# Input projection of the latent tokens by seven block products instead of eight, in two passes over the weights

## The chip, the cores and the metric

One core of one Trainium2 chip runs one launch. The metric is device time in microseconds (us), the median over several executions. Five engines work beside each other, each through its own instructions in order: TensorE (PE in the rows; its weight loads are PEld), VectorE (DVE), ScalarE (ACT), GpSimd (POOL) and SyncE (SP), which issues most of the DMAs.

## The reference, cut

One layer over 256 context tokens and 2048 latent tokens of width 1024. Both groups go through one wide input projection, here in fp32:

```python
h = rmsnorm(x, rms_g) * (1 + scale) + shift
q, k, v, z_a, glu, z_b, gates = jnp.split(h @ w_in + b_in, PROJ_SPLITS, axis=-1)
y_a = attend(q, k, v) * jax.nn.silu(z_a)
y_b = conv_branch(glu, dw_w, dw_b, ln_g, ln_b) * jax.nn.silu(z_b)
g_a, g_b = jnp.split(jax.nn.sigmoid(gates), 2, axis=-1)
m = g_a * (y_a @ w_proj_a) + g_b * (y_b @ w_proj_b)
return x + gate * (m @ w_out), k, v
```

`w_in` has 1024 rows and 5632 columns, 44 blocks of 128: 4 of q, 4 of k, 4 of v, 4 of z_a, 8 of glu (4 of values, 4 of gates), 4 of z_b, 16 of g. The convolution in `conv_branch` has 31 taps per channel over the sequence of `a * sigmoid(b)`. Latent tokens attend to a window on a 32 x 64 grid and to cached context; context tokens to context.

## The kernel before

Every fp32 operand of a matrix product is split in a high and a low half (fp32r), and a product is three matmuls: high by high, high by low, low by high.

The tokens lie in SBUF, already normalized and turned (`h_hi`, `h_lo`), in four chunks of 512 latent tokens and one of 256 context tokens. `block_list` gives the order of the 44 column blocks, `unit_list` that of the units: a unit is one block by one chunk, eight steps over k of three matmuls (L825 to L827), 24 matmuls of 512 columns (256 for context). A unit of v is the other way round, 128 tokens by 256 columns (L820 to L822), since the attention wants values by tokens. So each block of weights is loaded once (`load_w`, 512 KB in one of two buffers `w_raw`), rounded on ScalarE (`high`, L488), its rest taken on VectorE (`low`, L606), and used by all five chunks one after the other. Four PSUM banks take turns; a unit is evicted to a staging tile by ScalarE (`evict`, L516 to L533) or VectorE (L702 to L732, for v, the low halves of q and k, and the glu product) and stored to HBM.

The glu products of a channel block fill `glu_out` (all 2304 tokens with their padding). The convolution runs on VectorE in three spans of 773 tokens for each of four channel blocks, 31 taps each (L763 the first, L766 the rest), summed in SBUF (`conv_acc`). A tap stands behind every unit, four at a time (`CONV_QUOTA`), from the first glu blocks to the end of the projection.

Gate columns of the residual gate (`gate_products`, L677 and L680, from a load `w_gate` of 1 MB) are summed on VectorE and finished by one small matmul (L918) among the first blocks.

Around it: at the start the tokens are loaded, normalized and turned by transposes (L801), with the first units of three blocks between them. At the end `first_scores` puts the first score products of the attention between the last units, and `turn_probs` (L1235, transposes of the exponents) begins the attention behind the last unit. GpSimd makes the attention's bias tables meanwhile (L1436, L1442).

## Time and profile before

| | |
|---|---|
| median of 3 runs | 1853.76 us (1852.98 to 1853.89) |
| span of the profiled execution | 1852.1 us |
| TensorE busy | 1822.2 us, 98% of the span |
| VectorE busy | 1009.6 us, 55% |
| ScalarE busy | 543.2 us, 29% |
| GpSimd busy | 142.8 us, 8% |
| first transposed exponents of the attention (L1235) | 1149.74 us after the span's start |

The profiled execution's own time is not given apart from its span; the span lies 1.66 us below the median of the runs. The table is read from the busiest engine down: the share of busy time says which engine can set the end, the list of waits says where it stood still, and the start times of one line's instructions, taken inside one stage, say what one unit costs there. The mean duration of a matmul's row is longer than its share of the engine's time, since the next one begins before it ends.

### The profile page before, as it was taken

To read this page: it belongs to the slowest core of one execution; us is meant where nothing else is said; L and a number is where in the kernel's file an instruction comes from. 1 tells how busy PE (TensorE), PEld (TensorE's weight loads), DVE (VectorE), ACT (ScalarE), POOL (GpSimd) and SP (SyncE) were. 2 spreads that over 40 slices of the span, in tenths; PEclk is the share of its full clock that TensorE was granted. 3 is DMA by queue.
4 is the path that set the end of the run, shared out by engine and by line. 5 is a ranking of instruction groups with operands and counts; after the bars stand their busy time and mean duration, and the time that the engine had idled before them with its cause. 6 is when DMAs were issued, how large, how long until landed. Compare 5 with 4: busy or idle time off the path is not lost.

```text
span 1852.1 us, 27347 instructions
## 1 busy us (share of the span) xinstructions
PE 1822.2 (98%) x10747; PEld 1558.5 (84%) x10747; DVE 1009.6 (55%) x1706; ACT 543.2 (29%) x1065; POOL 142.8 (8%) x216
## 2 busy tenths in 40 slices
PE   6999999999999999999999999999999999999998
PEld 3888899988888888888888888888988888888887
DVE  3644512121098438825970796777777655654444
ACT  3731101021111111211111113667778322322221
POOL 0100000000000000000000003423323100000000
PEclk9999999999999999999999999999999999999999
DMA  9535523133033212211220143987884767653321
GB/s 322 172 117 149 142 64 129 62 130 120 9 77 91 65 35 77 83 40 49 78 80 29 60 141 111 214 227 188 198 175 126 246 212 243 193 182 148 143 96 57
DMA packets 209946, 235.10 MB, mean 127 GB/s; under 512 B 48043, under 2 KB 156955, under 8 KB 206619
## 3 DMA queue, kind: packets, MB, share of 16 engines
q1 hardware_dynamic: 208456, 225.11, 40.0%
q10 hardware_dynamic: 1363, 8.24, 2.0%
q8 instruction: 86, 1.41, 0.3%
q14 instruction: 41, 0.34, 0.1%
HBM read 152.52 MB, written 80.78 MB: 126 GB/s over the span
## 4 chain that ended last, share of the span: by engine, by line
PE 96%; ACT 1%; issue 1%; SPq 1%; DVE 1%; DMA 1%; ACTq 0%; POOLq 0%; DVEq 0%; POOL 0%
PE banks L825 18%; PE banks L826 18%; PE banks L827 18%; PE banks L1269 5%; PE banks L1820 4%; PE banks L1819 4%; PE banks L1821 4%; PE banks L1782 3%; PE banks L1784 3%; PE banks L1783 3%; PE banks L1235 2%; PE banks L820 2%; PE banks L822 2%; PE banks L821 2%; PE banks L1241 2%; PE banks L1210 1%
## 5 line engine op out<-in xcount | busy, mean ns | idle before, releaser
L825 PE MATMUL banks<-h_hi,w_hi 128*128 128x512 f32 (+1 forms) x1600 | 592.9, 371 | 1.1 <-DVE h_lo L631 1.1
L826 PE MATMUL banks<-h_lo,w_hi 128*128 128x512 f32 (+1 forms) x1600 | 588.9, 368 | 0.0
L827 PE MATMUL banks<-h_hi,w_lo 128*128 128x512 f32 (+1 forms) x1600 | 588.9, 368 | 0.0
L766 DVE SCALAR_TENSOR_TENSOR conv_acc<-glu_out,taps,conv_acc 128x773 f32<-128x773 f32 x360 | 371.1, 1031 | 12.3
L825 PEld LDWEIGHTS banks<-h_hi,w_hi 128*128 128x128 f32 x1600 | 301.6, 189 | 57.2 <-DVE h_lo L631 4.0
L827 PEld LDWEIGHTS banks<-h_hi,w_lo 128*128 128x128 f32 x1600 | 301.5, 188 | 50.6
L826 PEld LDWEIGHTS banks<-h_lo,w_hi 128*128 128x128 f32 x1600 | 301.7, 189 | 49.0
L533 ACT ACTIVATE out_stage<-banks,param_cols 128x512 f32<-128x512 f32 (+1 forms) x120 | 77.2, 647 | 439.6 <-PE banks L827 439.4
L1376 ACT ACTIVATE probs<-scores,stat 128x640 f32<-128x640 f32 (+2 forms) x128 | 106.7, 833 | 51.2 <-DVE stat L1303 49.6
L1782 PE MATMUL banks<-y_hi,wp_hi 128*128 128x512 f32 (+1 forms) x320 | 119.2, 373 | 1.5 <-DVE y_lo L1991 1.5
L1784 PE MATMUL banks<-y_hi,wp_lo 128*128 128x512 f32 (+1 forms) x320 | 117.7, 368 | 0.0
L1783 PE MATMUL banks<-y_lo,wp_hi 128*128 128x512 f32 (+1 forms) x320 | 117.5, 367 | 0.0
L1820 PE MATMUL banks<-wo_lo,mo_hi 128*128 128x512 f32 (+1 forms) x296 | 114.3, 386 | 0.0
L1819 PE MATMUL banks<-wo_hi,mo_hi 128*128 128x512 f32 (+1 forms) x296 | 114.1, 386 | 0.0
L1821 PE MATMUL banks<-wo_hi,mo_lo 128*128 128x512 f32 (+1 forms) x296 | 113.9, 385 | 0.0
L1303 DVE CUSTOM_DVE_ANT_0 scores<-banks,bias 128x640 f32<-128x640 f32 (+2 forms) x128 | 105.4, 824 | 10.7 <-PE banks L1213 9.7
L732 DVE SCALAR_TENSOR_TENSOR glu_out<-banks,param_cols,h_f 128x512 f32<-128x512 f32 (+1 forms) x20 | 14.0, 698 | 174.5 <-PE banks L827 174.5
L606 DVE SCALAR_TENSOR_TENSOR w_lo<-w_raw,w_hi 128x1024 fp32r<-128x1024 f32 x44 | 53.2, 1221 | 102.1 <-ACT w_hi L488 102.1
L1317 DVE COPY probs_t<-banks 96x256 f32<-96x256 f32 (+3 forms) x128 | 62.3, 487 | 72.0 <-PE banks L1235 72.0
L1422 POOL MEMSET bias<- 128x256 f32 x18 | 4.7, 313 | 1049.0 <-PE banks L827 1031.9
L820 PE MATMUL banks<-w_hi,h_hi 128*128 128x256 f32 x288 | 81.7, 284 | 0.0
L822 PE MATMUL banks<-w_hi,h_lo 128*128 128x256 f32 x288 | 81.5, 283 | 0.0
(166 smaller groups left out, 2489.5 us busy)
## 6 DMA issues: line engine op xcount, KB each, us to landing
w_raw<-in_w_in SPq DMA_DIRECT2D x44, 512.0 KB, 3.9
proj<-out_stage SPq DMA_DIRECT2D x80, 256.0 KB, 2.0
gates_in<-proj SPq DMA_DIRECT2D x64, 256.0 KB, 3.0
q_split<-q_rows SPq DMA_DIRECT2D x8, 1152.0 KB, 5.5
w_ada<-in_w_ada SPq DMA_DIRECT2D x8, 1024.0 KB, 10.9
x_out<-in_x_sample SPq DMA_DIRECT2D x16, 512.0 KB, 3.4
out_y_sample<-x_out SPq DMA_DIRECT2D x15, 512.0 KB, 2.6
k_hi<-k_hi_rows SPq DMA_DIRECT2D x10, 640.0 KB, 8.5
```

What stands on the lines that cost most here:

```text
L766: op = dve.scalar_tensor_tensor(dst, src, tap, dst, ALU.mult, ALU.add)
L820: pe.matmul(out, h_hi[e][:, k, tok], w_hi[:, pair, k], start=first, stop=False)
L822: op = pe.matmul(out, h_lo[e][:, k, tok], w_hi[:, pair, k], start=False, stop=last)
L825: pe.matmul(out, w_hi[:, s, k], h_hi[c][:, k], start=first, stop=False)
L826: pe.matmul(out, w_hi[:, s, k], h_lo[c][:, k], start=False, stop=False)
L827: op = pe.matmul(out, w_lo[:, s, k], h_hi[c][:, k], start=False, stop=last)
L1782: pe.matmul(out, wp_hi[:, o, kk], y_hi[c][:, kk], start=(k == 0), stop=False)
L1783: pe.matmul(out, wp_hi[:, o, kk], y_lo[c][:, kk], start=False, stop=False)
L1784: last = pe.matmul(out, wp_lo[:, o, kk], y_hi[c][:, kk], start=False, stop=(k == 3))
L1819: pe.matmul(out, mo_hi[c][:, k, tok:tok + P], wo_hi[h][:, j, k], start=(k == 0), stop=False)
L1820: pe.matmul(out, mo_hi[c][:, k, tok:tok + P], wo_lo[h][:, j, k], start=False, stop=False)
L1821: last = pe.matmul(out, mo_lo[c][:, k, tok:tok + P], wo_hi[h][:, j, k], start=False, stop=(k == KC - 1))
```

## The change

The latent part of the projection is computed in 2 x 2 blocks: a pair of column blocks (256 columns, B in two halves over k and two over columns) by two chunks of 512 tokens (A in two halves over tokens and two over k). Instead of eight block products there are seven (the scheme of Strassen in Winograd's form): P1, P2, P6, Q5, P7, P4, Q3, each 4 steps of k by 3 matmuls of 512 columns. Their factors are the blocks themselves or sums of them, S1 to S4 of tokens and T1 to T4 of weights. A pair with its two chunks is called a quad below, 84 matmuls.

- **Two passes.** `FIRST` has 20 pairs by tokens 0 to 1023, `SECOND` 22 pairs by tokens 1024 to 2047. Each pair's weights are loaded (1 MB, `load_pair`, one buffer `w_raw`), summed and split in each pass. Blocks 0 to 3 of g by the first two chunks remain eight plain `UNITS` at the start, before the first quad.
- **Context between.** The 256 context tokens go through all 44 blocks in plain units between the passes. Their weights are loaded again, block by block, in a ring of five buffers, three from block 37 on.
- **Sums.** GpSimd makes T1 to T4 (`weight_sums`, four sums of 128x512 for a quad) and the low halves of q and k (`key_low`); the token sums, 128x2048, once for each pass: three by GpSimd (`operand_sums`), one by VectorE (`third_sum`), rounded by ScalarE (`s_high`), with low halves by VectorE (`s_low`). ScalarE copies PSUM to staging in the middle of a quad's products (`first_part` to `fourth_part`), VectorE adds a bank to a staged part (`sum_11`, `sum_12`, `sum_22`), ScalarE applies bias and function (`finish_part`).
- **Banks.** P1, P6, P7 and P4 of a quad follow each other on one bank, summing on; Q5 and Q3 on another; P2 has bank 4. `product_order` lays P4 and Q3 of a quad between the first products of the next.
- **Values.** v is computed with columns on the partitions like the rest and turned by 64 transposes.
- **Convolution.** A tap now reads `glu_out` and sums in PSUM banks 5 to 7, 1009 tokens in the first pass and 1310 in the second (`tap`, L1470 the first, L1473 the rest), 8 taps in a usual quad of the first pass and 6 of the second. `conv_copy` (ScalarE) brings a finished block to SBUF.
- **Places.** The gate columns stand among quads 0 to 3 with one buffer `w_gate`; `first_scores` stands behind Q3 of the last quad and waits for the eighth `conv_copy`; `turn_probs` begins behind P4 of the last quad. The attention and what follows are the same but for buffer places.

```diff
+FACTORS = {"P1": ("A11", "B11"), "P2": ("A12", "B21"), "P6": ("S2", "T2"), "Q5": ("S1", "T1"), "P7": ("S3", "T3"),
+           "P4": ("A22", "T4"), "Q3": ("S4", "B22")}
...
+def product_order():
+
+    order = []
+    for first, end in ((0, NQ1), (NQ1, LAST_A)):
+        for q in range(first, end):
+            order += [("P1", q), ("P2", q)]
+            order += [("P4", q - 1)] if q > first else []
+            order += [("P6", q)]
+            order += [("Q3", q - 1)] if q > first else []
+            order += [("Q5", q), ("P7", q)]
+        if end == NQ1:
+            order += [("P4", q), ("Q3", q)]
+    a, b = LAST_A, LAST_B
+    order += [("P1", a), ("P2", a), ("P4", a - 1), ("Q3", a - 1), ("P1", b), ("P2", b)]
+    return order + [(n, q) for n in ("P6", "Q5", "P7", "Q3", "P4") for q in (a, b)]
...
+    def load_pair(sp, q):
+
+        if q == NQ1:
+            sp.wait_ge(mm, CU0 + BLOCK_UNIT[35] + 1)
+        elif q:
+            sp.wait_ge(w_lod, 4 * q)
...
+            pool.tensor_tensor(t1, b11, b12, ALU.add).then_inc(w_t, 1)
+            pool.wait_ge(w_t, 4 * q + 1)
+            pool.tensor_tensor(t2, t1, b22, ALU.add).then_inc(w_t, 1)
...
+            pool.tensor_tensor(t3, b12, b22, ALU.add).then_inc(w_t, 1)
...
+            pool.tensor_tensor(t4, t2, b21, ALU.add).then_inc(w_t, 1)
...
+        def second_part(q):
+            kind, cols = cols_of(q)
+            wait_c_free(act, q, "C12")
+            act.wait_ge(mm, MM_AT["P6", q])
+            act.activation(slot_ap(q, "C12"), banks[:, q % 2], ACT.Identity, bias=bias_of(kind, cols[1]), scale=-1.0).then_inc(copied, 1)
...
+        def sum_11(q):
+            dve.wait_ge(mm, MM_AT["P2", q])
+            dve.wait_ge(copied, ACT_AT["s1", q])
+            dve.tensor_tensor(slot_ap(q, "C11"), Z, slot_ap(q, "C11"), ALU.add).then_inc(summed, 1)
...
+        def product(name, q, start):
+            a, b = OP_AT[FACTORS[name][0]], W_AT[FACTORS[name][1]]
+            w = buf(q)
+            out = banks[:, {"P1": q % 2, "P6": q % 2, "P7": q % 2, "P4": q % 2, "Q5": 2 + q % 2, "Q3": 2 + q % 2, "P2": 4}[name]]
+            order = tile_order if PAIRS[q][0] == "q" else lambda ap: ap
+            pe.wait_ge(w_lod, 4 * q + GROUP_OF[name])
+            for k in range(H):
+                hi, lo = order(a_hi[a][:, k]), order(a_lo[a][:, k])
+                for j, (x, y) in enumerate(((w_hi, hi), (w_hi, lo), (w_lo, hi))):
+                    op = pe.matmul(out, x[w][:, b, k], y, start=(start and k == j == 0), stop=(k == H - 1 and j == 2),
+                                   skip_group_check=not start)
+            op.then_inc(mm, 1)
...
+        def p6(q):
+            if q == 0 or q == NQ1:
+                pe.wait_ge(s_lod, 2 + 8 * (q == NQ1))
+            pe.wait_ge(copied, ACT_AT["s1", q])
+            product("P6", q, False)
```

Three places show how the instructions stand. The first is VectorE in the middle of the projection: before, the first glu products (`glu_out`), the low halves of weights (`w_lo`) and the taps of the convolution, nineteen and eleven in a row.

```order
L606 SCALAR_TENSOR_TENSOR w_lo<-w_raw,w_hi 128x1024
L732 SCALAR_TENSOR_TENSOR glu_out<-banks,param_cols,h_f_64 128x512 x4
L732 SCALAR_TENSOR_TENSOR glu_out<-banks,param_cols,h_f_64 128x256
L606 SCALAR_TENSOR_TENSOR w_lo<-w_raw,w_hi 128x1024 x2
L763 TENSOR_SCALAR conv_acc<-glu_out,taps,param_cols 128x773
L766 SCALAR_TENSOR_TENSOR conv_acc<-glu_out,taps,conv_acc 128x773 x19
L606 SCALAR_TENSOR_TENSOR w_lo<-w_raw,w_hi 128x1024
L766 SCALAR_TENSOR_TENSOR conv_acc<-glu_out,taps,conv_acc 128x773 x11
```

After, one quad of the first pass on VectorE: the low halves of the next pair in four groups (`t_raw` holds the weight sums), the three sums (`out_stage` with a bank) and eight taps in groups of one to three.

```order
L1399 SCALAR_TENSOR_TENSOR w_lo_85<-w_raw,w_hi_83 128x1024
L1425 TENSOR_TENSOR out_stage<-banks,out_stage 128x512
L1473 SCALAR_TENSOR_TENSOR banks<-glu_out,taps,banks 128x1009 x2
L1399 SCALAR_TENSOR_TENSOR w_lo_85<-t_raw_87,w_hi_83 128x1024 x2
L1473 SCALAR_TENSOR_TENSOR banks<-glu_out,taps,banks 128x1009
L1430 TENSOR_TENSOR out_stage<-banks,out_stage 128x512
L1399 SCALAR_TENSOR_TENSOR w_lo_85<-w_raw,w_hi_83 128x512
L1473 SCALAR_TENSOR_TENSOR banks<-glu_out,taps,banks 128x1009 x3
L1435 TENSOR_TENSOR out_stage<-banks,out_stage 128x512
L1473 SCALAR_TENSOR_TENSOR banks<-glu_out,taps,banks 128x1009 x2
```

Taps that stood in long rows now stand between sums, each of which waits for a product, and the low halves that a coming product waits for. The second place is ScalarE at the start of the first pass, after the change: the last plain units' evictions (L1057), the roundings of the token sums (`a_hi` from `s_raw`), then the first copy of quad 0 (L1103), which P6 of quad 0 waits for.

```order
L1057 ACTIVATE out_stage<-banks,param_cols 128x512 x4
L1097 ACTIVATE a_hi_51<-s_raw_67 128x2048
L1097 ACTIVATE a_hi_52<-s_raw_68 128x2048
L1097 ACTIVATE a_hi_53<-s_raw_69 128x2048
L1057 ACTIVATE out_stage<-banks,param_cols 128x512
L1097 ACTIVATE a_hi_54<-s_raw_70 128x2048
L1103 ACTIVATE out_stage<-banks,param_cols 128x512
L1083 ACTIVATE w_hi_84<-w_raw 128x1024
```

Before, there was no such sum, and ScalarE went from evictions and modulation straight to the next units. The third place is ScalarE at the hand-over to the attention. Before, the first exponents (`probs`) stood ahead of the last two evictions:

```order
L533 ACTIVATE out_stage<-banks,param_cols 128x256
L1376 ACT_TABLE_LOAD
L1376 ACTIVATE probs,exp_sums<-scores,stat 128x544
L1376 ACTIVATE probs,exp_sums<-scores,stat 128x640
L533 ACT_TABLE_LOAD
L533 ACTIVATE out_stage<-banks,param_cols 128x256 x2
L1386 ACTIVATE probs_t<-banks 128x384
```

After, the copies of the last two quads, four finishing steps and the eighth copy of the convolution (`conv_out`) stand ahead of them:

```order
L1115 ACTIVATE out_stage<-banks,param_cols 128x512 x2
L1143 ACTIVATE out_stage<-out_stage 128x512 x4
L1159 ACTIVATE conv_out<-banks 128x1310
L2444 ACT_TABLE_LOAD
L2444 ACTIVATE probs,exp_sums<-scores,stat 128x544
L2444 ACTIVATE probs,exp_sums<-scores,stat 128x640
L1121 ACT_TABLE_LOAD
L1121 ACTIVATE out_stage<-banks,param_cols 128x512 x2
L2454 ACTIVATE probs_t<-banks 128x384
```

The exponents moved behind the convolution's last copy, and the two last copies of the quads (L1121) behind the exponents.

## Rows read from the trace of the kernel before

**Rows 1.** The page's first and fourth parts: busy us, share, instructions; chain by engine.

```profile
span 1852.1 us, 27347 instructions
...
PE 1822.2 (98%) x10747; PEld 1558.5 (84%) x10747; DVE 1009.6 (55%) x1706; ACT 543.2 (29%) x1065; POOL 142.8 (8%) x216
...
PE 96%; ACT 1%; issue 1%; SPq 1%; DVE 1%; DMA 1%; ACTq 0%; POOLq 0%; DVEq 0%; POOL 0%
```

**Rows 2.** TensorE's list of waits: us in total, times, longest.

```profile
PE banks L853 <- DMA tap_rows<-in_dw_w: 8.1, 1, 8.1
```

**Rows 3.** ScalarE's timeline at a block's end: start us, us, what.

```profile
721.40 0.69 ACT L533 ACTIVATE out_stage<-banks,param_cols 128x512 f32<-128x512 f32 x1 [4.75 <-PE banks L827]
726.84 0.69 ACT L533 ACTIVATE out_stage<-banks,param_cols 128x512 f32<-128x512 f32 x1 [4.75 <-PE banks L827]
729.71 0.48 ACT L533 ACTIVATE out_stage<-banks,param_cols 128x256 f32<-128x256 f32 x1 [2.18 <-PE banks L827]
```

**Rows 4.** A window of the front: its length, busy us, granted clock, DMA.

```profile
core 0: us, PE busy (x) PEld busy (x) DVE busy (x) ACT busy (x) POOL busy (x), PEclk, DMA share, GB/s
...
600.00:1000.00 400.00, 400.00 (x1946) 338.87 (x1945) 233.38 (x232) 63.86 (x88) 0.00 (x0) 1.00 0.19 63
```

**Rows 5.** TensorE's timeline at the start: eight transposes between products.

```profile
76.94 1.04 PE L801 MATMUL banks<-ident,x_rows 128*128 128x128 f32 x8
77.73 0.47 PE L825 MATMUL banks<-h_hi,w_hi 128*128 128x512 f32 x1
```

**Rows 6.** Groups by form, VectorE and ScalarE: busy us, mean ns of one.

```profile
L766 DVE SCALAR_TENSOR_TENSOR conv_acc<-glu_out,taps,conv_acc 128x773 f32<-128x773 f32 x360 | 371.1, 1031 | 12.3
...
L606 DVE SCALAR_TENSOR_TENSOR w_lo<-w_raw,w_hi 128x1024 fp32r<-128x1024 f32 x44 | 53.2, 1221 | 102.1 <-ACT w_hi L488 102.1
...
L1303 DVE CUSTOM_DVE_ANT_0 scores<-banks,bias 128x640 f32<-128x640 f32 x64 | 52.1, 814 | 1.4 <-PE banks L1213 1.2
...
L488 ACT ACTIVATE w_hi<-w_raw 128x1024 fp32r<-128x1024 f32 x44 | 46.1, 1052 | 105.1 <-PE banks L822 97.3 <-PE banks L827 6.1 <-DMA w_raw<-in_w_in 1.7
...
L1303 DVE CUSTOM_DVE_ANT_0 scores<-banks,bias 128x768 f32<-128x768 f32 x32 | 30.4, 950 | 0.1
...
L2079 DVE TENSOR_TENSOR banks<-banks,gate_rows 128x512 f32<-128x512 f32 x35 | 24.5, 700 | 97.4 <-PE banks L1821 97.4
...
L732 DVE SCALAR_TENSOR_TENSOR glu_out<-banks,param_cols,h_f 128x512 f32<-128x512 f32 x16 | 12.0, 751 | 154.5 <-PE banks L827 154.5
```

**Rows 7.** Groups by form on GpSimd, in the same columns.

```profile
L1436 POOL TENSOR_TENSOR bias_cols<-col_mask,bias_window 128x512 f32<-128x512 f32 x8 | 10.3, 1293 | 0.0
...
L1442 POOL TENSOR_TENSOR bias<-bias_cols,row_mask 128x512 f32<-128x512 f32 x8 | 8.4, 1050 | 0.0
```

**Rows 8.** Timelines of GpSimd and VectorE where both work.

```profile
1129.10 5.30 POOL L1436 TENSOR_TENSOR bias_cols<-col_mask,bias_window 128x384 f32<-128x384 f32 x3 [2.83 <-DMA col_mask<-in_col_mask]
...
1131.74 1.84 DVE L766 SCALAR_TENSOR_TENSOR conv_acc<-glu_out,taps,conv_acc 128x773 f32<-128x773 f32 x1
...
1161.25 3.02 POOL L1436 TENSOR_TENSOR bias_cols<-col_mask,bias_window 128x384 f32<-128x384 f32 x3
...
1161.98 0.81 DVE L1303 CUSTOM_DVE_ANT_0 scores<-banks,bias 128x640 f32<-128x640 f32 x1
```

**Rows 9.** DMA issues, median us to landing; a gate's steps; a window under two loads.

```profile
w_gate<-in_w_ada SPq DMA_DIRECT2D x4, 1024.0 KB, 6.2
...
139.64 5.62 DVE L680 SCALAR_TENSOR_TENSOR gate_acc<-w_gate,silu_c,gate_acc 128x256 f32<-128x256 f32 x14
...
131.00:132.00 1.00, 1.00 (x6) 0.84 (x5) 0.00 (x0) 0.16 (x1) 0.00 (x0) 1.00 1.12 334
```

**Rows 10.** TensorE's timeline where the attention begins.

```profile
1149.74 0.38 PE L1235 MATMUL banks<-ident,probs 128*96 128x128 f32 x2
...
1151.78 0.40 PE L1211 MATMUL banks<-k_lo,q_split 128*128 128x512 f32 x1
1152.01 0.28 PE L1212 MATMUL banks<-k_hi,q_split 128*128 128x256 f32 x1
```

2196 lines of the change are left out of this document (1534 added, 662 removed).

## Prediction

> **What bounds the kernel now.** I read the page's first part, then its chain of waits: TensorE is busy for 98% of the span and 96% of the chain that ended last is its work [rows 1]. So I looked only for what shortens TensorE's row of work and for new waits on it. The list of what TensorE waited for is short, and its longest entry is a load of taps at the very start, 8.1 us [rows 2]. From 600 to 1000 us TensorE is busy all 400.00 us [rows 4]. VectorE is busy 55% of the time and ScalarE 29% [rows 1]: there is room for work moved onto them, but it is not endless.
>
> The price of a matmul is read from the evictions. Inside a block they follow each other 5.44 us apart with 512 columns (721.40, 726.84) and 2.87 us with 256 (729.71) [rows 3]. With 24 matmuls in a unit that is 226.7 and 119.6 ns each; the mean durations of single rows are pipelined and longer, so I don't use them. The granted clock there is 1.00, the 2.4 GHz level [rows 4].
>
> **TensorE's work.** Before, 40 blocks x 4 chunks are 160 units x 5.44 = 870.4 us, and the latent values 32 units x 2.87 = 91.8, together 962.2. After, 8 plain units remain (43.5) and there are 42 quads: 22 pairs of blocks in two token halves, less the two pairs that the units do in the first half. A quad is 7 products x 12 matmuls x 226.7 ns = 19.04 us, where the plain way would take 96 matmuls, 21.76. 42 x 19.04 = 799.8, so 843.3: **118.9 less**. The context units are the same (44 x 2.87 before as after). New are 64 transposes of values; eight transposes at 76.94 let the next product start 0.79 us later [rows 5], so 64 take 6.3. Small turns of context values add an estimated 0.7. TensorE's row of work gets shorter by 118.9 - 7.0 = **111.9 us**.
>
> **Does VectorE follow?** In a quad it makes three low halves of 128x1024 (1.22 each) and one of half the size (0.7, as the rows of 512): 4.4; three sums of a PSUM bank with a staged tile (0.70, as the row with a PSUM input and output): 2.1 [rows 6]; glu products, on average 0.3; and taps. A tap now writes 128x1009 in PSUM. No row has that size. Rows with a PSUM input go up by 0.136 us from 640 to 768 elements (0.814 to 0.950), 1.06 ns an element, and 512 take 0.751 [rows 6]: 0.751 + 497 x 1.06 = 1.28, with a gap 1.30. Eight of them are 10.4. Sum 17.2 of 19.04. In the second pass 6 taps of 1310 elements, 0.751 + 798 x 1.06 = 1.60, with a gap 1.62, are 9.7, and the sum is 16.5. It fits, with 1.8 to 2.5 us to spare; the sums and low halves are placed so that TensorE asks for them 5 us or more later, which covers an order that isn't ideal. The old taps, 360 of 1.03 us, were in the same way hidden. ScalarE makes 3 x 1.05 + 0.6 of high halves and seven steps of 0.69 [rows 3, 6], about 8.5 of 19.04.
>
> **GpSimd beside VectorE** is the risk. The quad's four weight sums (128x512) cost it 1.05 to 1.29 each by its rows of that size [rows 7], about 4.8 a quad, double in a q or k quad. While three GpSimd sums ran from 1129.10 (5.30 us, against 3.02 for the same three at 1161.25), a tap with both inputs in SBUF took 1.84 in place of its mean of 1.03. The scores, with one input in PSUM, took 0.81 beside GpSimd at 1161.98, as their mean is 0.814 [rows 6 to 8]. So the new taps should not be touched, and of VectorE's steps only the low halves are. The low halves take only 4.4 us of 19, so I let one or two of the four sums meet one; at 1.2 us each that is 0 to 2.4 a quad. I take 1, and VectorE stays below 19.04.
>
> The Trainium skill ("SBUF — State Buffer", section "Who interferes with whom") says the same of the pair: a VectorE instruction with two inputs in SBUF contends with a GpSimd instruction that reads SBUF, and one with at most one such input doesn't. The trace agrees (1.84 against 1.03, and 0.81 against 0.814). By the same section the pair is an exclusive lock for a whole instruction, which speaks against the low halves: held back by all four sums, VectorE's quad would be 17.2 + 4.8 = 22.0, the end that the third rival reaches in its own way.
>
> **New waits on TensorE.** None of these stands in the trace of before, so each is bounded by zero from below, and from above by the rows it is made of.
> - Start of pass 1. The operand sums of 128x2048 on GpSimd and VectorE and four roundings of that size on ScalarE (two of 1.05 each) stand between the last units and product P6 of quad 0. The third sum and the last GpSimd sum wait for the seventh unit, and on ScalarE the roundings stand ahead of quad 0's first copy, which P6 waits for. GpSimd's sum of 128x2048 is worth four of 512, 4.2 to 5.2. That gives some 4.7 + 3.8 behind unit 7, against unit 8, P1 and P2 (5.44 x 2), then P7 behind a late second copy: 0 to 10, I take **5**.
> - Gate columns. A gate's load of 1 MB takes 6.2, 14 of its 16 VectorE steps 5.62 [rows 9], in one buffer, between the first quads. The matmul of a gate can wait for the chain: 0 to 8, I take **4**.
> - Context stage. 44 x 2.87 = 126 us in which all weights are loaded again (22 MB) beside stores and next operands, about 35 MB or 278 GB/s. With w_raw and w_gate in flight the queues moved 334 GB/s [rows 9], so it fits with a sixth to spare. VectorE has in the first blocks 4.2 us a block (lows, sums, two left-over taps) against 2.87, three blocks late; the ring falls to three slots at the end: 0 to 40 if loads set the pace, I take **6.5**.
> - Start of pass 2. Pair 21's load follows the last context unit, lands some 8 us into quad 20 and stands on ScalarE ahead of copies: 0 to 9, I take **4.5**.
> - Hand-over. The first scores wait for the eighth convolution copy, which stands on ScalarE behind the last sum and finish: 0.65 + 0.65 + 1.4, about 2.8; the first turned exponents wait for c21, 0.7. Before, the first turned exponents stood at 1149.74 right behind the last product [rows 10], so this wait is new. 0 to 5, I take **3.5**.
>
> Together 23.5 (0 to 72). The attention and tail code are the same: 1852.1 - 1149.74 = 702.4 from the first transposed exponents on.
>
> **Sum.** Span 1852.1 - 111.9 + 23.5 = 1763.7. The profiled execution's span is 1.66 below the median of the runs (1853.76), so the time is 1763.7 + 1.7 = **1765.4 us**, 4.8% less.
>
> **Rivals.**
> 1. All waits are covered: 1765.4 - 23.5 = 1741.9, and between the two lie covers that I have judged too small. For it: the loops on the other engines have spare time before these places. Against: the edges are serial chains over four engines. 0.12.
> 2. VectorE sets the quads. Its 17.2, with waits for its own inputs in order and the low halves held up, becomes 19.5 to 20.5. 42 x 0.46 = 19 to 42 x 1.46 = 61: 1784 to 1826. For it: spare time is only a tenth and the taps wait in one order with sums that come at fixed products. Against: deadlines of 5 us. 0.15.
> 3. Slower. GpSimd's sums and VectorE exclude each other in full, taps too: 17.2 + 4.8 = 22.0 in pass 1 and 16.5 + 4.8 = 21.3 in pass 2, 20 x 2.96 + 22 x 2.26 = 109 more: 1765 + 109 = 1874. It decides from a mean quad of 21.1 us on (1765 + 42 x 2.1 = 1853). For it: 1.84 against 1.03. Against: 0.81 beside GpSimd. 0.05.
> 4. Loads set the pace of the context stage: up to 40 in place of 6.5, 1799. For it: 278 GB/s wanted of 334 seen. Against: that was reached with two loads only. 0.06.
> 5. The change doesn't do what it says: the q pairs read their tokens in runs of 16, and if those matmuls ran at half speed, 4 quads x 19 = 76 more, 1841. The attention reads its keys out of a grid in short runs too, and there 512 columns take 0.23 us (1151.78 to 1152.01) [rows 10], which is full speed. 0.02.
>
> **How the numbers follow.** My forecast has 0.60, the rivals 0.12, 0.15, 0.05, 0.06 and 0.02. The range from 1741 to 1802 takes in the forecast, the first rival, the lower half of the second and the fourth: 0.60 + 0.12 + 0.07 + 0.06 = 0.85; the ends of the single waits, 72 in all, are not all reached at once. A measurement of this kernel can tell about 0.2% (3.7 us) from no change. Faster by more: all but the third rival and a little of the others, 0.94; within it 0.01; slower 0.05.
>
> **What would show it.** In the trace of after, P1 of one quad to P1 of the next should stand 19.04 us apart in the middle of both passes, with VectorE below 95% busy there; taps of 1009 should take 1.2 to 1.35 and 1310 1.5 to 1.7, beside GpSimd too; TensorE's list of waits should name the copies of quads 0 and 20, the gates and the eighth convolution copy, for 23 us in all beyond the first 60. I am wrong if quads are longer in the middle of a pass, if the low halves take far over 1.2 us, if context blocks stand over 3.1 us apart, or if the attention is longer than 702.4.

## The result

The changed kernel takes **1843.11 us** (median of 4 runs, 1836.84 to 1844.10); the kernel before took 1853.54 beside it. The ratio is 0.9935, with a 95% interval of 0.9920 to 0.9951: 0.65% faster, where I had forecast 1765.4 us and 4.8%. The time lies 41 us above the end of my range. The profiled execution, the longest of the four, took 1844.10 with a span of 1842.3, so 78.6 us more than the forecast span of 1763.7 are to be found.

The page of after, its first part and the row of TensorE's clock (the columns are those of [rows 1]):

```profile
span 1842.3 us, 27352 instructions
...
PE 1746.7 (95%) x9931; PEld 1469.4 (80%) x9931; DVE 1259.5 (68%) x1768; ACT 829.0 (45%) x1435; POOL 492.6 (27%) x438
...
PEclk9988999999999999999999999999999999999999
```

TensorE is busy 75.5 us less than before [rows 1], where I had taken 111.9 off its work, and idle for 95.6 us of the span. The clock's row is not full everywhere. Windows of the trace say where to look: the middle of a pass is as forecast, and the projection as a whole isn't. Those of after, first two stretches of usual quads, then the whole of it from 90 us to the attention (columns: window and length, busy us and instructions of each engine, granted clock, DMA share, GB/s):

```profile
395.20:433.28 38.08, 38.08 (x169) 31.53 (x168) 34.26 (x34) 19.00 (x25) 11.98 (x8) 1.00 0.38 118
...
990.61:1047.70 57.09, 57.09 (x253) 47.30 (x252) 44.85 (x40) 23.59 (x31) 16.38 (x12) 1.00 0.25 88
...
90.00:1141.00 1051.00, 986.17 (x4778) 825.47 (x4777) 777.32 (x750) 472.52 (x645) 348.24 (x243) 0.97 0.44 132
```

In the first, P1 of quads 14, 15 and 16 stand at 395.20, 414.24 and 433.28: 19.04 us each, TensorE without a gap, VectorE 17.13 of 19.04. In the second (quads 35 to 37, the second pass) VectorE needs 14.95. From 90 to 1141 TensorE stands still for 64.8 us; in the same part of the kernel before, from 90 to 1149, it was busy all 1059.00 us at a clock of 1.00. What it waits for from 60 to 1145 us, longest sum first (columns: us in total, times, longest):

```profile
PE banks L1927 <- DVE cw_lo L1505: 12.8, 6, 7.9
PE banks L1872 <- DVE gate_acc L1491: 8.5, 4, 4.6
PE banks L1863 <- DVE out_stage L1425: 7.8, 2, 3.9
PE banks L1792 <- ACT out_stage L1109: 7.7, 4, 2.7
PE banks L2276 <- DMA k_lo<-k_lo_rows: 7.1, 1, 7.1
PE banks L1792 <- issue: 5.2, 3, 4.4
PE banks L1792 <- DVE a_lo L1419: 5.0, 1, 5.0
PE banks L1947 <- DVE ctx_stage_r L1527: 3.0, 1, 3.0
```

L1927 are the context products, L1872 the gate matmuls, L1863 the turns of v, L1792 the products of quads (behind ScalarE's second copy L1109 it is P7), L2276 the first scores. Of the three waits marked "issue", for which the profile names no cause, the longest, 4.4 us, is P7 of quad 20. None of these waits stood in the kernel before.

**The clock.** Behind the longer waits the granted clock is at 0.50, 1.2 GHz instead of 2.4. Windows of after, the same columns:

```profile
100.00:107.00 7.00, 5.82 (x14) 4.59 (x15) 7.00 (x5) 2.97 (x4) 1.53 (x1) 0.51 0.51 164
...
322.00:328.50 6.50, 5.76 (x16) 4.74 (x17) 5.84 (x6) 3.75 (x5) 3.60 (x3) 0.50 0.00 1
...
636.00:642.50 6.50, 3.07 (x14) 3.10 (x15) 6.50 (x4) 0.00 (x0) 2.20 (x1) 0.50 0.03 10
...
701.00:707.50 6.50, 4.96 (x12) 3.97 (x13) 2.84 (x3) 1.96 (x3) 0.00 (x0) 0.50 0.36 119
```

They lie behind, and partly in, the waits of P6 of quad 0, of the first v turn, of a context product and of P7 of quad 20. A product that takes 2.72 us takes 5.2 to 5.3 there. There are 12 such stretches between 90 and 1141 us, 64.9 us in all; TensorE worked in 48.9 us of them, and half of that, **24.4 us**, is lost. My sum had no such term.

The kernel before has one such stretch too, ahead of the part that I had read. At its start TensorE waited 8.05 us until 11.70 [rows 2], then 3.43, 0.73 and 1.36 us until 24.43, and this window of before stands behind these waits:

```profile
23.80:27.10 3.30, 2.67 (x16) 0.59 (x16) 2.86 (x5) 1.15 (x2) 0.00 (x0) 0.50 1.14 326
```

By stretches of the program, from the starts of P1 in the trace of after and of the best version (x11_all, below). "Above the products" is the time less 2.72 (19.04 / 7) for each product; for the context stage it is TensorE's waits and the clock's loss there (from 520 to 687 us in after). The four products of the gates themselves, an estimated 4.7 us (four times 20.22 - 19.04, quad 2 of x11_all), are in the first row; the kernel before makes them too.

| stretch | forecast above the products | after | x11_all |
|---|---|---|---|
| quads 0 to 3 (start, gates) | 9.0 | 28.7 | 7.4 |
| q and k quads (4 to 6, 21 to 23) | 0 | 4.7 | 4.8 |
| v quads and the two behind (9 to 12, 26 to 29) | 6.3 | 21.4 | 9.1 |
| quads 13, 17, 33 | 0 | 10.2 | 0 |
| context stage | 6.5 | 25.5 | 14.9 |
| quad 20 | 4.5 | 7.1 | 0 |
| quad 40 to the first turned exponents | 3.5 | 11.0 | 5.0 |
| attention and tail, against 702.4 | 0 | -0.5 | 6.4 |
| sum | 29.8 | 108.1 | 47.6 |

108.1 - 29.8 = 78.3 of the 78.6 us.

**What holds VectorE up.** At the start and in the context stage VectorE's steps with two inputs in SBUF and GpSimd's token sums follow each other instead of running side by side. Timeline of after, VectorE and then GpSimd (start, duration, engine, line):

```profile
77.33 5.63 DVE L1399 SCALAR_TENSOR_TENSOR w_lo<-w_raw,w_hi 128x1024 fp32r<-128x1024 f32 x1
...
85.75 6.70 DVE L1409 TENSOR_TENSOR s_raw<-h_f,h_f 128x2048 f32<-128x2048 f32 x1
...
628.24 5.61 DVE L1409 TENSOR_TENSOR s_raw<-h_f,h_f 128x1024 f32<-128x1024 f32 x1
633.77 5.51 DVE L1505 SCALAR_TENSOR_TENSOR cw_lo<-cw_raw,cw_hi 128x1024 fp32r<-128x1024 f32 x1
639.21 1.21 DVE L1409 TENSOR_TENSOR s_raw<-h_f,h_f 128x1024 f32<-128x1024 f32 x1
```

```profile
76.94 4.93 POOL L972 TENSOR_TENSOR s_raw<-s_raw,h_f 128x2048 f32<-128x2048 f32 x1
...
85.41 4.90 POOL L976 TENSOR_TENSOR s_raw<-h_f,s_raw 128x2048 f32<-128x2048 f32 x1 [3.53 <-PE banks L1722]
...
627.32 5.45 POOL L972 TENSOR_TENSOR s_raw<-s_raw,h_f 128x2048 f32<-128x2048 f32 x1
632.84 5.36 POOL L976 TENSOR_TENSOR s_raw<-h_f,s_raw 128x2048 f32<-128x2048 f32 x1
```

A low half of 1.22 takes 5.5 to 5.6, and ends 1.1 us, about its own length, behind the end of GpSimd's sum (632.84 + 5.36 = 638.20; the half at 633.77 ends at 639.28). The context product at 639.43 had waited 7.85 for it. It goes the other way too: beside 14 gate steps of VectorE one GpSimd sum of 128x512 takes 7.27 in place of the 1.3 it needs alone:

```profile
129.85 7.27 POOL L954 TENSOR_TENSOR t_raw<-w_raw 128x512 f32<-128x512 f32 x1
...
129.86 0.59 DVE L1488 TENSOR_SCALAR gate_acc<-w_gate,silu_c 128x256 f32<-128x256 f32 x2
130.38 5.62 DVE L1491 SCALAR_TENSOR_TENSOR gate_acc<-w_gate,silu_c,gate_acc 128x256 f32<-128x256 f32 x14
```

The Trainium skill ("SBUF — State Buffer", section "Who interferes with whom") says that the ports shared by the two engines are an exclusive lock and that the order of issue decides who is blocked. The rows at 77 and 633 agree: GpSimd came first (76.94, 632.84), and VectorE's step was done only behind its sum. At 130 the sum and the first gate step start 0.01 us apart, so the profile can't say which came first.

### The profile page after: what moved, and what is told of

It is laid out like the page before. It is cut to its first block, busy times and chain, and to the rows that moved or that the text cites. A ratio compares the mean times of both kernels' runs of the same rounds, so it can differ in the third digit from the quotient of the medians.

```text
span 1842.3 us, 27352 instructions
## 1 busy us (share of the span) xinstructions
PE 1746.7 (95%) x9931; PEld 1469.4 (80%) x9931; DVE 1259.5 (68%) x1768; ACT 829.0 (45%) x1435; POOL 492.6 (27%) x438
## 4 chain that ended last, share of the span: by engine, by line
PE 73%; DVE 9%; DMA 6%; issue 6%; ACT 3%; SPq 2%; POOL 1%; DVEq 0%; ACTq 0%; POOLq 0%
PE banks L1792 29%; PE banks L2335 5%; PE banks L2887 4%; PE banks L2888 4%; PE banks L2889 4%; PE banks L2850 4%; PE banks L2852 3%; PE banks L2851 3%; DMA w_raw<-in_w_in 3%; PE banks L2301 2%; DVE banks L1473 2%; PE banks L2307 2%; DVE w_lo L1399 2%; PE banks L1927 2%; PE banks L1928 2%
## 5 line engine op out<-in xcount | busy, mean ns | idle before, releaser
L1792 PE MATMUL banks<-a_hi,w_hi 128*128 128x512 f32 x1176 | 469.8, 399 | 18.6 <-ACT out_stage L1109 7.7
L1792 PE MATMUL banks<-a_lo,w_hi 128*128 128x512 f32 x1176 | 465.5, 396 | 0.0
L1792 PE MATMUL banks<-a_hi,w_lo 128*128 128x512 f32 x1176 | 465.3, 396 | 0.0
L1473 DVE SCALAR_TENSOR_TENSOR banks<-glu_out,taps,banks 128x1009 f32<-128x1009 f32 (+1 forms) x240 | 342.0, 1425 | 4.0
L1792 PEld LDWEIGHTS banks<-a_hi,w_hi 128*128 128x128 f32 x1176 | 225.2, 191 | 74.1 <-ACT out_stage L1109 11.0
L1792 PEld LDWEIGHTS banks<-a_hi,w_lo 128*128 128x128 f32 x1176 | 224.7, 191 | 49.5
L1792 PEld LDWEIGHTS banks<-a_lo,w_hi 128*128 128x128 f32 x1176 | 225.3, 192 | 47.4
L1399 DVE SCALAR_TENSOR_TENSOR w_lo<-t_raw,w_hi 128x1024 fp32r<-128x1024 f32 x84 | 114.3, 1394 | 22.0 <-POOL t_raw L958 14.4
L1927 PE MATMUL banks<-hc_hi,cw_hi 128*128 128x256 f32 x352 | 103.4, 294 | 15.2 <-DVE cw_lo L1505 12.8
L1083 ACT ACTIVATE w_hi<-t_raw 128x1024 fp32r<-128x1024 f32 x84 | 88.5, 1055 | 62.0 <-POOL t_raw L951 44.4
```

The costliest lines, as they stand in the source:

```text
L1083: act.activation(w_hi[b][:, a:e], src, ACT.Copy, scale=scale).then_inc(w_hid, 1)
L1399: dve.scalar_tensor_tensor(w_lo[b][:, a:e], src, scale, w_hi[b][:, a:e].bitcast(F32), ALU.mult, ALU.subtract).then_inc(w_lod, 1)
L1473: op = dve.scalar_tensor_tensor(dst, src, by, dst, ALU.mult, ALU.add)
L1792: op = pe.matmul(out, x[w][:, b, k], y, start=(start and k == j == 0), stop=(k == H - 1 and j == 2), skip_group_check=not start)
L1927: pe.matmul(out, cw_hi[s][:, k], hc_hi[:, k], start=(k == 0), stop=False)
```

## The experiments

The times are medians; the ratio is against the kernel before on the same chip. Executions of the changed kernel lie 7.3 us apart (1836.84 to 1844.10), those of the kernel before 0.9, and quads 10, 17 and 27 differ by 2 to 4 us between traces without an edit near them. So a gain of a few us is read from the stretch that was edited, and not from the time alone.

**x1_gate_psum.** The gate sums go to PSUM bank 5 (`ps_gacc`), all but the last step, so VectorE's gate steps have one input there.

```diff
...
-                        op = dve.scalar_tensor_tensor(gacc[:, e], wgate[:, kc], by, gacc[:, e], ALU.mult, ALU.add)
+                        dst = gacc if kc == KC - 1 else ps_gacc
+                        op = dve.scalar_tensor_tensor(dst[:, e], wgate[:, kc], by, ps_gacc[:, e], ALU.mult, ALU.add)
```

> The residual gate's column sums are kept in a PSUM bank instead of SBUF (only the last of eight steps writes SBUF), nothing else is changed. Theory (VectorE instructions with two inputs in SBUF and GpSimd sums shut each other out, so the rows of 16 gate steps hold GpSimd's weight sums T3 of quad 2, 7.27 us, and two sums in turn stretch the third row of gate steps to 9.84): T3 falls to about 1.3 us, the third row of gate steps to about 5.6 to 6.2, the wait of P7 in quad 1 for its second copy (2.14) goes, quads 1 to 3 (32.16, 21.31, 23.77 us) lose 3 to 8 us together, 1835 to 1840 us in all. Rival (the length of the chain load, 16 steps, matmul alone sets these quads): T3 short as well, but quads 1 to 3 unchanged within 1 us, 1843.

1837.01 us, 0.9901 to 0.9934. Quads 1 to 3 take 29.77, 20.22 and 20.22 in place of 32.16, 21.31 and 23.77, 7.0 us less, and the wait of P7 of quad 1 is gone. GpSimd's sum that took 7.27 beside the gate steps now takes 1.30:

```profile
129.48 1.30 POOL L955 TENSOR_TENSOR t_raw<-w_raw 128x512 f32<-128x512 f32 x1
```

The theory holds. One gate wait of 4.8 us stays: the lock was part of the gates' price, their order (x11) the other.

**x2_ctx_sums.** The second pass's token sums all on VectorE (`second_sums`), in halves of 128x1024 between the context blocks; `operand_sums` of GpSimd falls away, and the roundings and low halves of the sums begin one block later.

```diff
-        operand_sums(1)
...
-                if n in (26, 27):
-                    third_sum(1, slice(2 * (n - 26), 2 * (n - 26) + 2))
...
+                if 25 <= n < 33:
+                    second_sums(n - 25)
...
```

> The four token sums of the second pass are all made by VectorE in halves of 128x1024, one for each context block 25 to 32, where before GpSimd made three of 128x2048 and VectorE one. Theory (GpSimd's sums of 5.4 us each held VectorE's low halves of the context weights back for their whole length, and TensorE waited 7.85 us and then ran at 0.5 of its clock): the wait of 7.85 at 639 and the stretch of 0.5 behind it go, context blocks 25 to 40 follow each other 2.9 us apart, the context stage is 10 to 12 us shorter, 1831 to 1834 us. Rival (the ring of weight buffers or the loads set the pace there): the wait stays over 5 us, 1840 to 1846.

1831.66 us, 0.9864 to 0.9897. VectorE does more work and is done sooner. Its timeline, with the same two operations that took 5.61 and 5.51 in after:

```profile
630.94 1.23 DVE L1518 SCALAR_TENSOR_TENSOR cw_lo<-cw_raw,cw_hi 128x1024 fp32r<-128x1024 f32 x1 [0.52 <-ACT cw_hi L1163]
632.08 1.22 DVE L1422 TENSOR_TENSOR s_raw<-h_f,h_f 128x1024 f32<-128x1024 f32 x1
```

The wait of 7.85 and the stretch at 0.50 behind it are gone, and from P1 of quad 19 to P1 of quad 20 it takes 181.62 in place of 191.47. The lock was the cause of that wait.

**x4_conv_early.** The convolution's copy on ScalarE stands ahead of the first copy and of the next pair's rounding, which waits for a load.

```diff
+            for j in range(8):
+                if conv_due[j][0] == q - 1 and j != 3:
+                    conv_copy(j)
             first_part(q)
             if prepare:
                 high(q + 1, 0)
-            for j in range(8):
-                if conv_due[j][0] == q - 1 and j != 3:
-                    conv_copy(j)
```

> ScalarE copies a finished convolution block out of PSUM ahead of the first copy of the quad, instead of behind the rounding that waits for the next weights. Theory (the first tap of the next block waits for that copy, 7.9 us in quad 16, VectorE then comes late with the low halves, the single weight buffer is loaded late, and P7 of the next quad waits 2.67 and 2.21 us for its second copy): VectorE's wait falls under 4 us, the waits of P7 in quads 17 and 33 (24.18 and 23.03 us) go, both come down to 19 to 20, 1833 to 1837 us. Rival (table loads on ScalarE, 1.28 us each, four in quad 17, are the cause): VectorE's wait falls, but quads 17 and 33 stay over 22, 1842 to 1844.

1823.52 us, 0.9823 to 0.9852: the largest single gain, 19.6 us, and more than expected. In after the copy came late and VectorE stood still for it:

```profile
456.98 1.06 ACT L1083 ACTIVATE w_hi<-w_raw 128x1024 fp32r<-128x1024 f32 x1 [0.99 <-DMA w_raw<-in_w_in]
457.95 0.99 ACT L1159 ACTIVATE conv_out<-banks 128x1009 f32<-128x1009 f32 x1
```

```profile
459.05 1.33 DVE L1470 TENSOR_SCALAR banks<-glu_out,taps,param_cols 128x1009 f32<-128x1009 f32 x1 [7.93 <-ACT conv_out L1159]
```

After the move quads 13, 17 and 33 take 19.04, where the rival had 17 and 33 stay over 22, and the v quads too are shorter, 23.82 and 20.84 in place of 28.33 and 26.47. There the delay had gone through SyncE's queue: the load of pair 11 stands behind a store of values, which waits for copies that were late with VectorE; it is issued at 306.19 in place of 312.85.

**x3_sum_first.** In the v quads VectorE's sum, which the turn waits for, goes ahead of the next pair's low half.

```diff
             taps_at(q, 0)
+            if PAIRS[q][0] == "v":
+                sum_11(q)
             if prepare:
...
-            sum_11(q)
+            if PAIRS[q][0] != "v":
+                sum_11(q)
```

> Alone on the changed kernel: in the two v quads of each pass VectorE's sum of C11 stands ahead of the low half that waits for the next pair's weights. Theory (the turns of values wait 3.90 and 3.87 us for that sum because it stands behind the low half, whose rounding waits for a load): both waits fall under 1 us and quads 10 and 27 (28.33 and 26.47) to 21 to 24, 8 to 12 us less in all, 1831 to 1836. Rival (VectorE is late there as a whole, since the taps came late behind the convolution's copy): the waits fall by less than half, 1838 to 1843.

1842.09 us, 0.9921 to 0.9952: nothing gained that can be told from no change, as the rival had it. The list of waits from 300 to 335 us:

```profile
PE banks L1866 <- ACT out_stage L1150: 5.4, 1, 5.4
```

The turn now waits for ScalarE's value copy, which stands behind a rounding that waits for the same late load. In the first pass the wait only changed its name. In the second it is 2.7 us in place of 3.87, still for VectorE's sum, and quad 27 takes 23.73; traces without this edit have 24.18 to 26.47 there, so that isn't told from no change either.

**x5_scores_last.** The first scores and their exponents stand behind product P4 of the last quads.

```diff
...
-        first_scores()
         p4(a)
         p4(b)
+        first_scores()
```

> The attention's first scores stand behind P4 of the last two quads instead of ahead of them, and ScalarE's first exponents behind the last two copies. Theory (the first keys land only at 1131.2, 17 us behind their issue, and TensorE stands still for 7.09 us with two products left to do): the two P4 fill the wait, which falls to 1 to 3 us, the first turned exponents stand at about 1134 to 1136 in place of 1140.4, 1837 to 1839 us. Rival (the chain of scores, minimum and exponents, hidden by the P4 before, costs as much as is won): 1841 to 1844.

1839.40 us, 0.9908 to 0.9937. The wait for `k_lo` falls from 7.09 to 1.7 and the first turned exponents stand at 1130.00, 10.4 us earlier; from P1 of quad 40 to them it takes 47.94 in place of 54.51, so 6.6 us come from the edit. But from there on it takes 708.1 in place of 701.9: a new wait of 3.3 for `y_halves` follows, and 6.2 of the 6.6 are given back. So the rival is right: the edit is worth 0.4 us by itself, and the rest of the 3.7 in the time lies in quads that it doesn't touch.

**x6_fillers.** 20 matmuls whose result nobody reads stand ahead of gate matmul 1, so that TensorE is busy in place of waiting there.

```diff
+                for i in range(20):
+                    pe.matmul(banks[:, 6], a_hi[0][:, 0, 0:P], a_hi[0][:, 0], start=True, stop=True)
                 gate_matmul(1)
```

> Twenty products of 512 columns that nothing reads (4.5 us at full clock) are put on TensorE in quad 1 right ahead of the second gate column's matmul, which waits 4.58 us there; no wait is taken away. Theory (the granted clock falls to 0.5 because TensorE stood still, and what follows pays for it): the matmul's wait falls to 0 to 1 us, the stretch at 0.5 from 134.15 to 144.39 gets shorter by half or more, P7 of quad 1 takes 2.7 to 3.5 (plus its wait for the copy) in place of 4.86, and the four quads from quad 0 on are 2 to 5 us shorter though more is computed. Rival (the clock has nothing to do with the wait): the 0.5 stretch stays as long, and the quads are as long or up to 1 us longer.

1836.57 us, 0.9889 to 0.9922: half of the theory holds. The gate wait is gone and the stretch at 0.50 behind it is 3.4 us in place of 10.2, but P7 now waits 3.0 for its own copy, and quads 0 to 3 take 99.03 in place of 99.45, not 2 to 5 us less. What was saved at the start isn't visible in its quads, so where the rest of the 6.5 us came from isn't settled (the v quads are 4.7 us shorter in this trace, without an edit there).

**x7_start.** At the start GpSimd's last token sum waits for VectorE's, and two copies of ScalarE go ahead of roundings.

```diff
                 pool.wait_ge(mm, 7)
+                pool.wait_ge(s_dve, 1)
...
         s_high(0, 0)
+        evict_unit(7)
         s_high(0, 1)
+        first_part(0)
         s_high(0, 2)
-        evict_unit(7)
...
```

> At the start GpSimd's last token sum waits until VectorE has made its own, and on ScalarE the last unit's eviction and quad 0's first copy stand between the roundings of the token sums instead of behind them. Theory (VectorE's sum, 6.70 us for 2.3 us of work, was shut out by GpSimd's, and quad 0's first copy stood behind what waited for it): VectorE's sum takes 2.2 to 2.6, P6 of quad 0 waits 0 to 1.5 us in place of 5.04, the clock stays at full or falls less, and quad 0 takes 14 to 17 us in place of 22.21; the gates behind it gain at most as much: 1833 to 1839 us. Rival (the roundings and low halves of the sums are simply too much work there): quad 0 stays at 19 to 22.

1839.88 us, 0.9913 to 0.9942. VectorE's sum takes 2.28 in place of 6.70, and the wait of 5.04 at P6 of quad 0 is down to 0.3. A wait of 7.5 stands at P7 instead, and quad 0 is longer than before the edit, 23.91 against 22.21, outside the theory (14 to 17) and the rival (19 to 22): the wait moved from one product to the next. Quads 1 and 3 gain 4.2.

**x9_q_plain.** The q quads read their tokens in plain order. The kernel leaves out the order that the attention wants, so what it returns isn't the layer's.

```diff
-            order = tile_order if PAIRS[q][0] == "q" else lambda ap: ap
+            order = lambda ap: ap
```

> The q pairs read their tokens in plain order and not in runs of 16, so q comes out in another order of tokens. Theory (runs of 16 columns cost TensorE 5%): quads 4, 5, 21 and 22 (19.88, 20.12, 19.85, 20.12) and the start of the quads behind them (19.47) come to 19.04 to 19.1, 3 to 5 us in all. Rival (the q and k quads are long for GpSimd's extra low halves): they stay at 19.9 to 20.1.

1837.25 us in a single run. The four q quads take 19.04 and 19.05 in place of 19.85 to 20.12. A product whose moving operand is read in runs of 16 takes 2.87 us, not 2.72.

**x12_stalls.** Waits and nothing else: TensorE waits ahead of P7 of four usual quads (the last two lines) for tiny steps of GpSimd (the lines ahead of them).

```diff
+    stall_at = {15: 2, 25: 4, 31: 7, 36: 10}
...
+        if q in stall_at:
+            pool.wait_ge(mm, MM_AT["Q5", q])
+            for i in range(stall_at[q]):
+                pool.tensor_tensor(tmp[:, 2:4], rstd[:, 0:2], half[:, 0:2], ALU.pow).then_inc(stalled, 1)
...
+            if q in stall_at:
+                pe.wait_ge(stalled, stalls_by[q])
```

> The changed kernel with four pure waits of TensorE put in, each ahead of product P7 of a quad that takes 19.04 us: in quads 15, 25, 31 and 36 it waits for 2, 4, 7 and 10 tiny steps of GpSimd (128x2, about 0.8 us each by the rows of that shape) that start when Q5 of the same quad has ended, so for an estimated 1.7, 3.3, 5.7 and 8.1 us, 19 in all. Nothing else is near, and no other engine's work is later than before. Theory (the clock at 0.5 follows from the wait itself): behind the longer of these waits TensorE's products run at 0.5 of the clock for 3.4 to 6.8 us, which costs half of that, so those quads take 19.04 plus the wait plus 1.7 to 3.4, and the time is 1843 + 19 + 4 to 10, 1866 to 1872. Rival (the clock fell for another reason at those places, the start, the context stage or busy neighbours): the quads grow by the wait alone, the granted clock stays 1.00, and the time is 1860 to 1863.

1870.70 us, 1.0067 to 1.0106, inside the theory's 1866 to 1872. The waits became 1.61, 6.07, 5.45 and 7.76 us, 20.9 in all (in quad 25 GpSimd was still at a key's low half). The quads, 19.04 before, take 20.95, 27.48, 26.17 and 29.45, 27.9 us more. The windows of quad 15 (its wait and what follows) and behind the other three waits:

```profile
412.40:433.20 20.80, 19.19 (x85) 15.57 (x84) 17.65 (x18) 10.58 (x13) 7.36 (x6) 1.00 0.34 103
...
805.00:811.50 6.50, 4.46 (x11) 3.50 (x12) 2.23 (x2) 0.00 (x0) 4.38 (x5) 0.50 0.62 209
...
938.00:941.20 3.20, 2.97 (x7) 2.40 (x8) 0.00 (x0) 0.00 (x0) 2.72 (x3) 0.50 0.00 0
...
1045.40:1050.40 5.00, 5.00 (x12) 3.95 (x13) 0.00 (x0) 0.00 (x0) 2.54 (x2) 0.50 0.00 0
```

Twelve matmuls take 5.0 us behind the longest wait, 2.72 elsewhere. The clock fell behind three of four waits, with nothing else changed, and cost 2.3, 1.5 and 2.6 us on top of them (half of TensorE's busy time in those stretches): the wait itself brings it. Theory right, rival wrong. With the waits as they came, the rival would be at 1843 + 21 = 1864. The four executions lie between 1866.07 and 1873.85, and the one profiled is the shortest: outside the four quads its span is 5.9 us shorter than that of after, so the quads and windows decide more than the time. The length of a wait alone doesn't tell whether the clock falls: ahead of P7 of quad 33 TensorE waits 2.21 us in both traces, and a stretch at 0.50 begins there in after and none in x12.

**x8_all.** x1, x2, x4, x5 and x7 together, and, as the diff shows, the load of gate 0 sooner and that of pair 2 ahead of gate 1, the left-over taps one a block, quad 20's second copy ahead of its roundings.

```diff
...
+                load_gate(0)
...
+                load_pair(sp, 2)
                 load_gate(1)
...
-                    for j, k in rest[2 * n:2 * n + 2]:
+                    for j, k in rest[n:n + 1]:
...
+            if q == NQ1:
+                second_part(q)
             if prepare:
                 high(q + 1, 0)
```

> All together: gate sums in PSUM, second token sums on VectorE, convolution copies early, scores behind the last P4, the start's new order; and three more: the first gate's load ahead of the last two unit stores and pair 2's load ahead of the second gate's, the left-over taps one a context block instead of two, and quad 20's second copy ahead of the rounding that waits for pair 21's load. Theory (waits and the clock behind them are all that was lost, and they add up): the four tested gains add to some 37 us (6, 11, 20 less what overlaps, 4), the start 5 to 8, the rest 5 to 10: 1785 to 1800 us, with TensorE's waits from 60 us to the attention under 25 us in place of 64 and its clock at 0.5 for under 25 us in place of 65. Rival (the waits only move to the next edge): 1805 to 1825.

1792.52 us, 0.9652 to 0.9680, in the middle of the theory's 1785 to 1800. Up to the first turned exponents TensorE waits 28.7 us (the theory had under 25) and its clock is at 0.50 for 18.6. Quad 20 takes 13.63 (five products, no wait left), and in the context stage one long wait stays (6.5 us). The wait at the start is now P7 of quad 0, 7.5 us.

**x10_all.** x8, with quad 0's second copy ahead of the roundings, GpSimd's sums of pair 1 behind three low halves of VectorE, x3's order, and the z load of the attention earlier.

```diff
-            if q == NQ1:
+            if q in (0, NQ1):
                 second_part(q)
...
             elif q == 1:
                 pool.wait_ge(mm, 6)
+                pool.wait_ge(s_lod, 6)
```

> The kernel with all changes together, and four more: quad 0's second copy ahead of the rounding of pair 1; GpSimd's weight sums of pair 1 wait until three of the four token-sum low halves are made; in v quads the sum of C11 ahead of the low half that waits for the next weights; and the first z load ahead of the last stores. Theory (P7 of quad 0 waited 7.51 us because its copy stood on ScalarE behind a finish that waits for VectorE, which alternated with GpSimd's sums for 13.14 us in place of 9.2; the values' turns waited 1.98 for a sum that stood behind a late load; the attention's second wait of 1.80 was for z): the low halves of the token sums take 9.2 to 10.5 us, P7(0) waits under 1.5 us, no stretch at 0.5 lies between 90 and 120, quad 0 takes 13.7 to 16 us in place of 24.39, quad 10 21 to 22.5 in place of 24.93, 1773 to 1781 us. Rival (VectorE has too much to do before quad 1, so the wait moves to P1 or P6 of quad 1 or the gates): 1784 to 1791.

1795.58 us, 0.9670 to 0.9702, above the theory and above the rival's 1784 to 1791: the aim is reached, quad 0 takes 13.71 and has no wait, and nothing is gained. The list of waits names what was next, the gates, as the rival had it:

```profile
PE banks L1898 <- DVE gate_acc L1514: 9.3, 1, 9.3
```

P1 of quad 2 begins at 137.49; in x8 it was 137.62. The same list has 5.5 us for the load of `k_lo`, in x8 2.2; the earlier z load is the one edit near it.

**x11_all.** x10 with the gates about one quad later on every engine and the z load back. The diff shows TensorE's gate products and the wait of VectorE's gate steps.

```diff
...
-            if q == 1:
-                gate_matmul(0)
...
             q5(q)
-            if q == 1:
-                gate_matmul(1)
+            if q in (1, 2):
+                gate_matmul(q - 1)
...
-            if g:
-                dve.wait_ge(gmm_done, g)
             for kc in range(KC):
+                if g and kc == KC - 1:
+                    dve.wait_ge(gmm_done, g)
```

> The last combined version with all four gates about one quad later on every engine (VectorE's gate steps at the ends of quads 0 to 2, TensorE's gate products after Q5 of quads 1 and 2 and in quad 3, the pair loads ahead of the gate loads in SyncE's queue) and the z load back where it was. Theory (the gate wait of 9.27 us in quad 1 and the clock at 0.5 behind it are what the start still costs): quad 1 falls from 33.08 to 20 to 22 us, quads 0 to 3 from about 97 to 82 to 86, and the time is 1773 to 1782. Rival (the wait moves on to the next product that needs VectorE, ScalarE or a load, as it did in the two versions before): quads 0 to 3 stay above 92 and the time is 1786 to 1796.

**1782.35 us** (1779.43 to 1784.65), 0.9591 to 0.9623: 3.9% faster than the kernel before and 61 us faster than the changed kernel, 0.35 us beyond the slow edge of the theory. Quads 0 to 3 take 78.1 (P1 to P1: 13.68, 22.98, 20.22 and 21.26). In x10 they took 87.2 and not the 97 of the expectation, so its 82 to 86 and the rival's 92 started from a wrong sum; the gain there is 9.1 us, and the wait for the gates is gone. What is left, from the list of waits from 60 to 1145 us:

```profile
PE banks L1963 <- DVE ctx_stage_r L1550: 6.6, 1, 6.6
PE banks L2342 <- DVE y_halves L2433: 3.9, 1, 3.9
...
PE banks L2292 <- DMA k_lo<-k_lo_rows: 2.2, 1, 2.2
```

The first ends at 520 us, and the trace leads it back to a load, over ScalarE's rounding and VectorE's low half of a context block:

```profile
515.87 1.06 ACT L1167 ACTIVATE cw_hi<-cw_raw 128x1024 fp32r<-128x1024 f32 x1 [7.11 <-DMA cw_raw<-in_w_in]
...
516.96 1.23 DVE L1528 SCALAR_TENSOR_TENSOR cw_lo<-cw_raw,cw_hi 128x1024 fp32r<-128x1024 f32 x1 [6.29 <-ACT cw_hi L1167]
```

That load of 512 KB was issued at 507.00 and landed at 515.85, 8.85 us for a median of 4.5, while the queues moved 335 GB/s. The second wait comes behind the first turned exponents, now at 1074.02, and a stretch of 6.8 us at 0.50 stands around it; from there on it takes 708.8, much as in x5. Why `y_halves` is late there was not looked into.

## Why the prediction was wrong

**TensorE's work: right.** Quads of 19.04 us stand in both passes, to a hundredth, and units, context units and the attention (701.9 for 702.4) are as forecast. One thing was left out: q quads take 19.85 to 20.12 and the k quad behind each pair of them 19.47, since it holds the last two products of a q pair: runs of 16 cost 5%. That is rival 5 with 5% in place of half speed, 4.7 us in all. The row that I set against it, 0.23 us in [rows 10], is one pair, rounded: over all 32 reads of 512 keys in the trace of before the next matmul begins 0.239 us later, 5% over 0.227. (For 384 keys it is 0.175 us, 1% over a price between those of 512 and 256 columns, so what short runs cost there isn't settled.) The turns of v cost 9.1 us (x11_all) where I had 6.3.

**VectorE follows: right.** A tap of 1009 takes 1.27 and one of 1310 takes 1.58 (forecast 1.28 and 1.60), and the same where most of it runs beside a GpSimd sum (38 and 43 of them): only one input lies in SBUF. VectorE's quad is 17.13 in the first pass (17.2) and 14.95 in the second (16.5). Rivals 2 and 3 did not come. The low halves of weights grew to a mean of 1.39 and 1.49, as the prediction allowed for; those that meet no GpSimd sum stay at 1.22. Rows of VectorE in after (columns: count, busy us, mean ns, idle before):

```profile
L1473 DVE SCALAR_TENSOR_TENSOR banks<-glu_out,taps,banks 128x1310 f32<-128x1310 f32 x120 | 189.7, 1581 | 1.7
L1473 DVE SCALAR_TENSOR_TENSOR banks<-glu_out,taps,banks 128x1009 f32<-128x1009 f32 x120 | 152.3, 1269 | 2.3
...
L1399 DVE SCALAR_TENSOR_TENSOR w_lo<-t_raw,w_hi 128x1024 fp32r<-128x1024 f32 x84 | 114.3, 1394 | 22.0 <-POOL t_raw L958 14.4 <-ACT w_hi L1083 7.0
```

**GpSimd beside VectorE: the mechanism right, its place wrong.** I priced the lock for the four small sums in a usual quad, where it costs little. It cost where I had not looked: for the token sums of 128x2048, which hold VectorE for 5 us at a time, and for the gates. x2 and x1 show it, with 11.5 and 6.1 us.

**New waits on TensorE: the step that failed.** I forecast 23.5 us; 64.8 stand in the trace. The places were named, but for two, and all but one were taken too small. By place, the waits alone, without the clock behind them:
- Start and gates: 9 forecast (bound 18), 16.0 found. The other 12.7 of the table's 28.7 are mainly the clock, 7.6, and the gates' own products, 4.7. Four engines hand work to each other there. Freeing one wait brought out the next, three times (x6, x7, x10); only when copies, sums and gates had all been moved did quads 0 to 3 fall to 7.4 above their products (x11).
- Context: 6.5 forecast (bound 40), 20.7 found. I had set VectorE's work in its first blocks against the product's time, but not GpSimd's sums in the later ones (x2: 9.9 us of it, clock included). Rival 4, loads at 278 of 334 GB/s, is seen in part: the wait of 6.6 that stays in x11 goes back to a load that landed late among transfers at 335 GB/s.
- The copy of the convolution, forecast only at the hand-over, stood on ScalarE behind a rounding that waits for a load, in both passes. In the v quads and in quads 13, 17 and 33 TensorE waits 14.3 us. x4 shows 19.6 us, clock included, half of it in the v quads.
- Hand-over: 3.5 forecast (bound 5), 8.1 found. I had counted the eighth copy, but not that the first scores would wait 7.09 us for the load of `k_lo`. x5 takes 6.6 us here and gives 6.2 back behind it.
- Start of pass 2: 4.5 forecast, 4.4 found. This one was right, with its cause: it is 0 once the second copy goes ahead (x8). The clock behind it makes it 7.1.

**The clock: a missing term.** 24.4 us in after, and x12 shows by itself that a wait is enough to bring it. From 90 to 1149 us the kernel before gave no sign of it: TensorE never stood still there, its clock never fell, and I held the clock at 1.00 as if that were given. The sign stood at its start, 0.50 from 23.80 to 27.10 behind waits for loads, and I hadn't looked there. Not all of the 24.4 is to be had back by keeping the clock up alone: in x6 one stretch shrank from 10.2 to 3.4 us and the quads stayed as long. The Trainium skill ("TensorE: Matmul & The Clock Gate", section "What's actually happening") says that the slow level is the default and activity releases it, and its table has two levels. The windows agree, with 0.50 and 1.00.

So of the 78.6 us some 41 are longer waits, 24 the clock behind them and 5 the short runs of q and k; of the other 8 the turns of v are 2.8, and 5 are not assigned. The first rival's argument against itself ("the edges are serial chains over four engines") was the right one, and I gave it too little weight: the forecast took at most half of each bound, but for the hand-over, where the waits at the start came near the top of theirs (16.0 of 18), those of the hand-over went beyond it (8.1 of 5), and most paid the clock on top.

## What to carry to other kernels

When a change makes the busiest engine's work shorter and puts serial steps at its edges, price each edge from its whole chain of engines, and add half of the time that TensorE will run at the low clock behind each longer wait; a stretch without a wait says nothing on that, so look at the clock behind the waits that there are, the start's too. Take a wait away by moving all that stands behind it: single moves gave 0 to 20 us here, and together, with a few more behind them, 61. Before two engines work side by side, list each step with two inputs in SBUF on VectorE next to each of GpSimd's, edges first: moving work onto the busier engine (x2) can be the faster way.
